# Three stages reordered in an eight-core decoder layer: the first two weight tiles, the memory attention, the last projection

## The chip, the cores and the metric

The kernel runs on the 8 NeuronCores of one Trainium2 chip. Every core executes the same program on its own rotation of the 512 tokens: it computes the first feed-forward network for all 512 tokens and everything after the mixer for its own 64 tokens, so the cores never exchange anything. The metric is the device time of the slowest core in microseconds (us). TensorE is called PE below, its weight loads PEld, VectorE DVE, ScalarE ACT, GpSimd POOL, and the queue that starts nearly all DMAs SP.

## The reference

One decoder layer on x (512 x 1024) with 256 memory tokens, all in float32:

```python
h = x + 0.5 * swiglu_ffn(rms_norm(h, ffn1_norm), ffn1_w_gu, ffn1_w_down)       # D_FF = 2816
h = h + hybrid_mixer(rms_norm(h, mix_norm), ...)        # causal conv (31 taps) || differential attention, then w_out
h = h + memory_cross_attention(rms_norm(h, xattn_norm), rms_norm(mem, mem_norm), w_xq, w_xkv, w_xo)   # 4 heads of 256
h = h + 0.5 * swiglu_ffn(rms_norm(h, ffn2_norm), ffn2_w_gu, ffn2_w_down)
y = rms_norm(h, final_norm)
# swiglu_ffn(x, w_gu, w_down) = (silu(x @ g) * (x @ u)) @ w_down;  rms_norm divides by sqrt(mean(x*x) + 1e-6)
```

## The kernel before

All weights stream from HBM as 94 tiles of 128 x 2048 float32 (1 MB), in the order of `PLAN`: 22 `gu1` tiles (each 128 gate and 128 up columns of the first network) with 12 `down1` tiles (its down projection in six groups, two halves each) between them, then the mixer's tiles, `out`, `xq`, `xk`, `xv`, `xo` (four each, the output projection and the memory attention), 22 `gu2` and 11 `down2` tiles of the second network. SP starts their DMAs in that order, ahead of use, as buffers come free. Every engine runs one hand-written instruction stream, and waits on semaphores; nothing is scheduled automatically, so the order in the code is the order on the engine.

Where all 512 tokens are computed (`gu1`, `down1`, `k`, `v`), each float32 product is made of three passes of rounded parts: weight high part (`w_hi`, a copy that ACT makes), weight low part (`w_lo`, a subtraction that DVE makes after it), and the same split of the activations (`n_hi` on ACT, `n_lo` on DVE). `product` (L1199) issues the three matmuls L1201, L1202 and L1203; a `gu1` tile is 16 products, 48 matmuls of 512 columns. From `out` on the 64 own tokens are the stationary operand and the weights go through as they are (`own_product`, L1208); the result has tokens in rows and is turned back by `fold_rows` (eight small matmuls, L1219 and L1220), which needs ACT's or DVE's copy of the bank into `rows` first.

**The start.** `SP` loads x in four pieces of two chunks and the first weight tile in four pieces, alternating; ACT (from L711) makes `n_hi` of two chunks, `w_hi` of the piece, and squares chunks 1, 2, 3, 5, 6 and 7 of x; DVE (from L1168) makes `n_lo` of two chunks and `w_lo` of the piece; POOL adds the squares up into `ss` (L757), and squares chunks 0 and 4 itself. PE warms up with 14 matmuls of ones (`keep_busy`), then waits for each two chunks in turn. The second tile is one DMA, one copy and one subtraction. After the first tile PE spreads the positions (L1378) and the lambdas (L1380) over partitions and sums `ss` (L1256, `token_sums`); after the first half of the second tile it spreads the root of that sum (L1262, `spread`), without which DVE can't scale any gate (L1007, L1009). The four `gu1` results in flight use PSUM banks 0 to 3, two tiles deep. DVE and ACT work on tile n+2's split first and then on tile n's result, in one queue each.

**Down projection.** `down1` writes four banks (4 to 7), DVE adds them to `hT` (L1032). PE starts a half when all four additions of the half before it are done. In all but the last group a `gu1` tile lies between two halves; in the last one (two chunks only) none does.

**Memory attention.** After the last `xk` tile PE folds units 4 to 7 (`fold_query(2)`, `fold_query(3)`), makes the scores of heads 0 and 1 and of heads 2 and 3 (`x_scores(0)`, `x_scores(1)`, 16 pairs of matmuls between them), turns each pair's probabilities (`x_turn`), and mixes them with the memory (`mix`), all four heads at once. Two rows of idle matmuls (`keep_halves_busy`, 9 and 7) stand ahead of `x_turn(1)` and `mix`. Between scores and turn DVE takes the maximum (L957), ACT the exponential (L537), DVE the reciprocal and a scaled identity (L964).

**The end.** A `down2` tile holds 256 rows of the matrix with all 1024 output columns, so both output banks finish with the last tile. Then both are copied, folded, added to `h_own`, squared, reduced by DVE, summed over partitions by PE, rooted, inverted and applied (L1165), and one DMA stores the output.

## Time and profile before

| | |
|---|---|
| median of 3 runs | 599.86 us (599.39 to 613.11) |
| the profiled execution | 600.94 us |
| its slowest core (core 1), first to last instruction | 599.2 us |
| all eight cores | 594.2 to 599.2 us |
| PE busy | 579.4 us, 97% |
| DVE, ACT, POOL busy | 270.1, 171.8, 116.2 us |
| chain that ended last | PE 93%, DVE 3%, DMA 2%, ACT 1%, issue 1% |
| HBM read | 105.38 MB, 176 GB/s over the span |

The busy time tells what share of the span an engine worked, the chain what the end waited for. With PE at 97% of the span and 93% of the chain, what matters is when PE stands still and at which clock it runs; the other engines matter where PE waits for them. All rows below are of core 1, the slowest, unless a row says otherwise.

### The profile page before, as it was taken

The page shows a single profiled execution, that of the slowest core. Times are in us where ns is not written, and L with a number is a line of the kernel's source. Part 1 is how long each engine was busy: PE and PEld are TensorE (multiplying, and loading weights), DVE is VectorE, ACT ScalarE, POOL GpSimd, SP SyncE. Part 2 cuts the span into 40 slices and gives each one's busy share as a digit, 9 for nine tenths or more (in the row PEclk, how much of TensorE's full clock was granted, in tenths as well). Part 3 has the DMA queues.
Part 4 walks back from the last instruction along what each step waited for, and adds up shares of the span by engine and source line. Part 5 has one row for each costly group of instructions (what it writes and reads, how often), then busy time and mean ns, then how long its engine had stood idle before and what let it go on. Part 6 is the DMA issues. An engine that isn't in the chain of part 4 may idle for free.

```text
span 599.2 us, 7559 instructions; the slowest of 8 cores (594.2 to 599.2 us)
## 1 busy us (share of the span) xinstructions
PE 579.4 (97%) x3250; PEld 426.0 (71%) x3250; DVE 270.1 (45%) x346; ACT 171.8 (29%) x232; POOL 116.2 (19%) x72
## 2 busy tenths in 40 slices
PE   5899999999999999999999999999999999999995
PEld 5578888888888888888888887647867357544442
DVE  2837544445354354354353433892942442132213
ACT  4724322123122222232222311662025332122111
POOL 2689996000000000000000000526810000000000
PEclk7889999999999999999999999999999999999998
DMA  7996223123232232231212322496459999999990
GB/s 198 329 321 215 94 72 140 72 85 126 70 125 86 71 140 71 86 125 70 72 70 71 140 71 91 185 290 212 169 184 341 313 337 342 339 345 322 331 341 21
DMA packets 18164, 106.14 MB, mean 177 GB/s; under 512 B 2769, under 2 KB 3921, under 8 KB 6098
## 3 DMA queue, kind: packets, MB, share of 16 engines
q1 hardware_dynamic: 18128, 105.65, 52.2%
q8 instruction: 26, 0.43, 0.3%
q14 instruction: 8, 0.07, 0.0%
q10 hardware_dynamic: 2, 0.00, 0.0%
HBM read 105.38 MB, written 0.26 MB: 176 GB/s over the span
## 4 chain that ended last, share of the span: by engine, by line
PE 93%; DVE 3%; DMA 2%; ACT 1%; issue 1%; SPq 0%; ACTq 0%
PE bank L1201 22%; PE bank L1202 22%; PE bank L1203 22%; PE bank L1208 15%; PE bank L1219 6%; PE bank L1243 2%; DMA hT<-in_xT 2%; PE bank L1220 1%; DVE n_lo L830 1%; PE bank L1266 1%; PE bank L1267 1%; DVE w_lo L1173 1%; ACT n_hi L466 0%; DVE o_r L826 0%; PE bank L1256 0%
## 5 line engine op out<-in xcount | busy, mean ns | idle before, releaser
L1201 PE MATMUL bank<-n_hi,w_hi 128*128 128x512 f32 x384 | 153.0, 398 | 8.2 <-DVE w_lo L1173 8.2
L1202 PE MATMUL bank<-n_lo,w_hi 128*128 128x512 f32 x384 | 151.6, 395 | 0.0
L1203 PE MATMUL bank<-n_hi,w_lo 128*128 128x512 f32 x384 | 151.3, 394 | 0.0
L814 DVE TENSOR_TENSOR w_lo<-w_raw,w_hi 128x2048 fp32r<-128x2048 f32 (+1 forms) x37 | 83.3, 2255 | 34.2 <-ACT w_hi L456 34.2
L1201 PEld LDWEIGHTS bank<-n_hi,w_hi 128*128 128x128 f32 x384 | 73.2, 191 | 25.7 <-issue 10.2
L456 ACT ACTIVATE w_hi<-w_raw 128x2048 fp32r<-128x2048 f32 (+1 forms) x37 | 68.6, 1860 | 71.2 <-PE bank L1203 68.1
L1203 PEld LDWEIGHTS bank<-n_hi,w_lo 128*128 128x128 f32 x384 | 73.4, 191 | 15.5
L1202 PEld LDWEIGHTS bank<-n_lo,w_hi 128*128 128x128 f32 x384 | 73.4, 191 | 15.3 <-issue 0.2
L1201 PE MATMUL bank<-h_hi,w_hi 128*128 128x512 f32 x176 | 68.7, 390 | 1.7 <-issue 1.7
L1203 PE MATMUL bank<-h_hi,w_lo 128*128 128x512 f32 x176 | 68.5, 389 | 0.0
L1202 PE MATMUL bank<-h_lo,w_hi 128*128 128x512 f32 x176 | 68.5, 389 | 0.0
L1208 PE MATMUL bank<-w_raw,op_a 128*64 128x512 f32 x240 | 55.6, 594 | 0.8 <-DVE op_a L928 0.4
L754 POOL COPY ss<-gate 128x512 f32<-128x512 f32 x1 | 0.6, 612 | 276.8 <-ACT gate L476 276.8
L1009 DVE TENSOR_TENSOR up<-bank,r_bc 128x512 f32<-128x512 f32 x22 | 15.2, 690 | 80.3 <-PE bank L1203 80.3
L1032 DVE SCALAR_TENSOR_TENSOR hT<-bank,hT 128x512 f32<-128x512 f32 x48 | 32.0, 687 | 32.3 <-PE bank L1203 32.3
L584 ACT ACTIVATE h_hi<-hf 128x512 fp32r<-128x512 f32 x22 | 13.9, 632 | 99.7 <-DVE hf L1012 99.7
L1201 PEld LDWEIGHTS bank<-h_hi,w_hi 128*128 128x128 f32 x176 | 33.0, 188 | 9.3 <-issue 2.5
L1203 PEld LDWEIGHTS bank<-h_hi,w_lo 128*128 128x128 f32 x176 | 33.0, 188 | 6.9
L1202 PEld LDWEIGHTS bank<-h_lo,w_hi 128*128 128x128 f32 x176 | 33.0, 188 | 6.8
L582 ACT ACTIVATE gate<-gate 128x512 f32<-128x512 f32 x22 | 13.9, 632 | 74.2 <-DVE gate L1007 74.2
L1208 PEld LDWEIGHTS bank<-w_raw,op_a 128*64 128x64 f32 x240 | 17.9, 137 | 23.9 <-issue 23.8
L806 POOL TENSOR_TENSOR taps_x<-u_win,par 128x992 f32<-128x992 f32 x8 | 24.8, 3129 | 17.8 <-ACT u_win L615 15.0
(214 smaller groups left out, 662.9 us busy)
## 6 DMA issues: line engine op xcount, KB each, us to landing
w_raw<-in_weights SPq DMA_DIRECT2D x94, 1024.0 KB, 13.7
hT<-in_xT SPq DMA_DIRECT2D x4, 512.0 KB, 9.6
w_raw<-in_weights SPq DMA_DIRECT2D x4, 256.0 KB, 9.0
memT_raw<-in_memT SPq DMA_DIRECT2D x1, 1024.0 KB, 23.4
w_raw<-in_weights SPq DMA_DIRECT2D x2, 512.0 KB, 3.6
mem_raw<-in_mem SPq DMA_DIRECT2D x1, 1024.0 KB, 10.6
const<-in_constants SPq DMA_DIRECT2D x1, 416.5 KB, 12.4
out_yT<-y SPq DMA_DIRECT2D x1, 256.0 KB, 2.6
```

Source lines behind the costliest of these rows:

```text
L456: act.activation(w_hi[HI_SLOT[n]][:, 0:w], w_raw[RAW_SLOT[n]][:, 0:w], ACT.Copy).then_inc(w_hi_act, 1)
L582: act.activation(gate[:, i % 2, :], gate[:, i % 2, :], ACT.Silu).then_inc(silu_done, 1)
L584: act.activation(h_hi[:, i % H_SLOTS, :], hf[:, i % 2, :], ACT.Copy).then_inc(h_hi_done, 1)
L806: pool.tensor_tensor(taps_x[m % len(taps_x)][:, :, :], windows, taps, ALU.mult).then_inc(taps_done, 1)
L814: dve.tensor_tensor(w_lo[s][:, 0:w], w_raw[s][:, 0:w], w_hi[HI_SLOT[n]][:, 0:w].bitcast(F32), ALU.subtract).then_inc(w_lo_dve, 1)
L1009: dve.tensor_tensor(up[:, b, :], bank[:, 2 * b + 1, :], r_bc[:, :], ALU.mult).then_inc(up_scaled, 1)
L1032: dve.scalar_tensor_tensor(out=hT[:, c, :], in0=bank[:, 4 + j, :], scalar=0.5, in1=hT[:, c, :], op0=ALU.mult, op1=ALU.add).then_inc(hT_rea ...
L1201: pe.matmul(dst, w[0], x[0], start=first, stop=False)
L1202: pe.matmul(dst, w[0], x[1], start=False, stop=False)
L1203: return pe.matmul(dst, w[1], x[0], start=False, stop=last)
L1208: return pe.matmul(dst[half, :], x, w, start=c < 2, stop=c >= count - 2)
L1219: pe.matmul(dst[0:OWN, :], w[:, 0:OWN], x, start=start, stop=stop)
```

## The change

The diff, cut to its core (the same edit repeated on another engine is left out):

```diff
-    return {"q": 0, "out": 2, "xq": 4, "xv": 6, "xo": 2, "down2": 2}[kind] + b
+    return {"q": 0, "out": 2, "xq": 4, "xv": 4, "xo": 2, "down2": 2}[kind] + b
-MIXED_BANK = (6, 7, 2, 3, 4, 5, 0, 1)
+MIXED_BANK = (4, 5, 6, 7, 0, 1, 2, 3)
-WARM_UP = 14
+WARM_UP = 28
-SQUARED = ((1, 2, 3, 5, 6, 7), tuple(range(DC)))
+SQUARED = (tuple(range(1, DC)), tuple(range(DC)))
...
+        def gu1_banks(i):
+            if i == 2:
+                return 5, 6
+            b = i % 2 if i < 2 else (i + 1) % 2
+            return 2 * b, 2 * b + 1
...
+            for p in range(FIRST):
+                load_piece(1, p)
             for n in range(1, N_TILES):
-                load(n)
-                if n == 1:
+                if n > 1:
+                    load(n)
+                else:
...
-                act.wait_ge(w_first[p] if p < FIRST - 1 else w_landed[0], 16)
-                act.activation(w_hi[0][:, cols], w_raw[0][:, cols], ACT.Copy).then_inc(w_hi_act, 1)
+                first_hi(0, p)
+            for p in range(FIRST):
+                first_hi(1, p)
                 for c in (2 * p, 2 * p + 1):
                     if c in SQUARED[0]:
                         square(0, c)
-            hi_part(1)
...
+                first_lo(0, p)
+            first_lo(1, 0)
+            first_lo(1, 1)
             dve.wait_ge(pos_landed, 16)
...
-            low_part(1)
+            first_lo(1, 2)
+            first_lo(1, 3)
...
-                    if i >= 2:
+                    if i == 2:
+                        pe.wait_ge(ang_ready, 1)
+                    elif i in (3, 4):
+                        pe.wait_ge(gate_scaled, i - 2)
+                        pe.wait_ge(up_scaled, i - 2)
+                    elif i > 4:
...
-                    order = ([(k, j) for k in range(DC) for j in range(2)] if i == 0
+                    order = ([(k, j) for k in range(DC) for j in range(2)] if i < 2
...
+                        if i < 2 and j == 0 and k % 2 == 0:
+                            pe.wait_ge(w_lo_dve, FIRST * i + k // 2 + 1)
+                        if (i, k, j) == (1, 4, 0):
+                            pe.wait_ge(pos_lam_ready, 1)
...
+                        if (i, k, j) == (1, 7, 0):
+                            token_sums(0, 4)
+                        if (i, k, j) == (2, 2, 0):
+                            spread(0, 4)
...
-                    else:
-                        pe.wait_ge(hT_ready, DC * g + HALF * half)
                     pe.wait_ge(h_lo_done, c1)
                     for j in range(HALF):
+                        if (g, half) != (0, 0):
+                            pe.wait_ge(hT_ready, DC * g + HALF * (half - 1) + j + 1)
...
-                    if i:
+                    if i in (1, 2):
                         fold_query(i - 1)
                     if i == 3:
+                        rows_copied("xk", 4)
+                        x_scores(0)
+                        fold_query(2)
                         fold_query(3)
-                        x_scores(0)
+                        x_turn(0)
                         x_scores(1)
-                        x_turn(0)
-                        keep_halves_busy(9, 0)
+                        pe.wait_ge(pT_act, 1)
+                        pe.wait_ge(pT_dve, 1)
+                        mix(0, range(0, 5))
                         x_turn(1)
-                        keep_halves_busy(7, 0)
-                        mix()
+                        mix(0, range(5, 6))
+                        pe.wait_ge(pT_act, 2)
+                        pe.wait_ge(pT_dve, 2)
+                        mix(0, range(6, 8))
+                        mix(1, range(DC))
...
-                    pe.wait_ge(gu_hidden, i + 1)
-                    for b in range(2):
-                        for k in range(2):
-                            c = 2 * i + k
-                            last = own_product(bank[:, rows_bank(("down2", b)), :], c, hid[:, c, :],
-                                               own_cols(n, k * D + b * 4 * P, 4 * P), FC)
+                    for k in range(4):
+                        b, c = divmod(4 * i + k, FC)
+                        if b == 0:
+                            pe.wait_ge(gu_hidden, c // 2 + 1)
+                        if k == 2 and i == 6:
+                            fold_rows("down2", 0)
+                        last = own_product(bank[:, rows_bank(("down2", b)), :], c, hid[:, c, :],
+                                           own_cols(n, k * 4 * P, 4 * P), FC)
                     last.then_inc(w_used, 1)
                     ffn2_fold(FC + i)
                     if i == FC // 2 - 1:
-                        fold_rows("down2", 0)
                         fold_rows("down2", 1)
-                        own_sums(2)
+                        pe.wait_ge(own_parts, 5)
+                        pe.wait_ge(own_sq, 6)
+                        sum_over_partitions(bank[:, 0, 0:OWN], [sq_parts[:, 0, :]] + [squares[:, c, :] for c in range(4, DC)]
+                                            ).then_inc(own_stat, 1)
```

So the second tile comes in four pieces too, with its own semaphores; `mix(p, chunks)` takes one pair of heads and some of the eight chunks; a `down2` tile holds 512 rows of one half of the output columns, so the first half of the output is finished in the sixth tile, and its copy (`i == 5`), fold, addition and squares (`i == 7`) stand in the middle of the stream on every engine. Work is left out nowhere but in the idle matmuls.

ACT's stream at the start, before (`w_hi_141` belongs to the first tile, `w_hi_142` to the second, `gate`, `up`, `hf` and `sq` hold squares of x):

```order
L466 ACTIVATE n_hi<-hT,par 128x512 x2
L718 ACTIVATE w_hi_141<-w_raw_110 128x512
L476 ACTIVATE up<-hT 128x512
L466 ACTIVATE n_hi<-hT,par 128x512 x2
L718 ACTIVATE w_hi_141<-w_raw_110 128x512
L476 ACTIVATE hf<-hT 128x512 x2
L456 ACTIVATE w_hi_142<-w_raw_111 128x2048
```

and now:

```order
L484 ACTIVATE n_hi<-hT,par 128x512 x2
L731 ACTIVATE w_hi_141<-w_raw_110 128x512
L731 ACTIVATE w_hi_142<-w_raw_111 128x512
L494 ACTIVATE gate<-hT 128x512
L731 ACTIVATE w_hi_142<-w_raw_111 128x512
L494 ACTIVATE gate<-hT 128x512
L494 ACTIVATE up<-hT 128x512
L731 ACTIVATE w_hi_142<-w_raw_111 128x512
```

No square stands ahead of the last `w_hi` piece of the first tile any more; all seven stand between and behind the pieces of the second.

DVE's stream in the memory attention, from the last copies of the folded keys on, before (`ISA` is the maximum, `RECIPROCAL` the inverse of the sum of exponentials):

```order
L951 COPY xk<-bank 128x4x64 x2
L957 ISA bank,small<-bank,mem_r 128x256
...
L964 TENSOR_SCALAR xfold<-const,small 128x128
L957 ISA bank,small<-bank,mem_r 128x256
...
L968 TENSOR_SCALAR pT<-bank,small 128x128
...
L964 TENSOR_SCALAR xfold<-const,small 128x128
L968 TENSOR_SCALAR pT<-bank,small 128x128
```

and now:

```order
L981 ISA bank,small<-bank,mem_r 128x256
...
L975 COPY xk<-bank 128x4x64
...
L988 TENSOR_SCALAR xfold<-const,small 128x128
L975 COPY xk<-bank 128x4x64
L992 TENSOR_SCALAR pT<-bank,small 128x128
L981 ISA bank,small<-bank,mem_r 128x256
...
L988 TENSOR_SCALAR xfold<-const,small 128x128
L992 TENSOR_SCALAR pT<-bank,small 128x128
```

The first pair's maximum now stands ahead of the last two key copies, and its probabilities are out before the second pair's maximum.

## Rows read from the trace of the kernel before

**Rows 1.** PE's waits: line, releaser, total us, times, longest.

```profile
PE bank L1201 <- issue: 1.7, 2, 0.8
```

**Rows 2.** Timeline, PE, first two tiles: start, duration, instruction, [idle before].

```profile
1.02 5.51 PE L1321 MATMUL bank<-ones 128*128 128x128 f32 x28 [1.02 <-POOL small L731]
11.82 0.77 PE L1201 MATMUL bank<-n_hi,w_hi 128*128 128x512 f32 x1 [5.29 <-DVE w_lo L1173]
...
25.25 0.47 PE L1201 MATMUL bank<-n_hi,w_hi 128*128 128x512 f32 x1 [2.08 <-DVE w_lo L1173]
...
29.75 1.12 PE L1378 MATMUL bank<-h_own,ones 1*128 1x512 f32 x2
...
32.03 0.47 PE L1201 MATMUL bank<-n_hi,w_hi 128*128 128x512 f32 x1
...
39.20 1.02 PE L1262 MATMUL bank<-sq,ones 128*128 128x512 f32 x2
```

**Rows 3.** Stretches: busy time of the five engines, granted clock, DMA, GB/s.

```profile
26.00:28.00 2.00, 2.00 (x6) 1.57 (x5) 2.00 (x4) 1.98 (x2) 0.24 (x1) 0.50 1.00 315
34.00:36.00 2.00, 2.00 (x6) 1.55 (x5) 0.88 (x1) 0.00 (x0) 1.92 (x2) 0.50 0.98 341
```

**Rows 4.** Timeline, DVE, from the start to the fifth tile's result.

```profile
10.98 0.69 DVE L1173 TENSOR_TENSOR w_lo<-w_raw,w_hi 128x512 fp32r<-128x512 f32 x1 [1.02 <-ACT w_hi L718]
13.17 1.42 DVE L830 SCALAR_TENSOR_TENSOR n_lo<-hT,par,n_hi 128x512 fp32r<-128x512 f32 x2 [1.49 <-ACT n_hi L466]
14.50 0.69 DVE L1173 TENSOR_TENSOR w_lo<-w_raw,w_hi 128x512 fp32r<-128x512 f32 x1
...
19.96 3.48 DVE L830 SCALAR_TENSOR_TENSOR n_lo<-hT,par,n_hi 128x512 fp32r<-128x512 f32 x2
...
47.81 2.28 DVE L814 TENSOR_TENSOR w_lo<-w_raw,w_hi 128x2048 fp32r<-128x2048 f32 x1
...
67.50 0.69 DVE L1009 TENSOR_TENSOR up<-bank,r_bc 128x512 f32<-128x512 f32 x1 [2.81 <-PE bank L1203]
...
78.38 0.69 DVE L1009 TENSOR_TENSOR up<-bank,r_bc 128x512 f32<-128x512 f32 x1 [3.89 <-PE bank L1203]
```

**Rows 5.** Timeline, POOL: its last add of squares, and a later, slow one.

```profile
24.72 1.52 POOL L757 TENSOR_TENSOR ss<-ss,hf 128x512 f32<-128x512 f32 x1 [0.17 <-POOL ss L757]
...
48.67 2.59 POOL L776 TENSOR_TENSOR ang_c<-ang_c,turn_scratch 128x512 f32<-128x512 f32 x1
```

**Rows 6.** Timeline, ACT: the high parts of the last two chunks of x.

```profile
17.48 1.32 ACT L466 ACTIVATE n_hi<-hT,par 128x512 fp32r<-128x512 f32 x2
```

**Rows 7.** Timeline of the memory attention, three engines.

```profile
489.13 1.89 PE L1208 MATMUL bank<-w_raw,op_a 128*64 128x512 f32 x8
...
492.06 0.69 DVE L913 COPY rows<-bank 128x512 f32<-128x512 f32 x1 [1.63 <-PE bank L1220]
...
493.45 1.28 ACT L462 ACT_TABLE_LOAD   x1
...
497.00 0.43 DVE L957 CUSTOM_DVE_ANT_0 bank<-bank,mem_r 128x256 f32<-128x256 f32 x1 [3.03 <-PE bank L1220]
...
498.51 0.29 DVE L964 TENSOR_SCALAR xfold<-const,small 128x128 f32<-128x128 f32 x1
...
500.45 0.43 DVE L957 CUSTOM_DVE_ANT_0 bank<-bank,mem_r 128x256 f32<-128x256 f32 x1 [1.65 <-PE bank L1220]
```

**Rows 8.** Chain that ended last, in order of time: start, duration, what.

```profile
511.68 5.18 PE bank L1208 x48
...
587.84 2.59 PE bank L1208 x12
...
593.35 0.60 DVE sq_parts L936
...
595.43 0.69 DVE y L1165
```

**Rows 9.** The page's 40 slices of 15 us: busy tenths of the DMA engines.

```profile
DMA  7996223123232232231212322496459999999990
```

More of the change, by code:

```diff
@@ L385, in first_piece, with piece_landed @@
             return slice(p * TILE // FIRST, (p + 1) * TILE // FIRST)
+        def piece_landed(n, p):
+            return w_first[n][p] if p < FIRST - 1 else w_landed[n]
         def hi_free(engine, n):
@@ L1321, in keep_busy @@
                     pe.matmul(bank[:, to, 0:P], ones[:, :], ones[:, :], start=True, stop=True)
-            def keep_halves_busy(times, to):
-                for _ in range(times):
-                    halved(bank[:, to, 0:P], ones, ones[:, :], True, True)
             def x_turn(p):
@@ L1331, in x_turn, with mix @@
                 for t in range(MT):
-                    last = halved(bank[:, 6 + t, p * P:(p + 1) * P], xp[:, p, t * P:(t + 1) * P], xfold[:, p, :],
+                    last = halved(bank[:, 2 + t, p * P:(p + 1) * P], xp[:, p, t * P:(t + 1) * P], xfold[:, p, :],
                                   True, True)
                 last.then_inc(xp_turned, 1)
-            def mix():
-                pe.wait_ge(pT_act, 2)
-                pe.wait_ge(pT_dve, 2)
-                for j in range(DC):
+            def mix(p, chunks):
+                heads = slice(p * P, (p + 1) * P)
+                for j in chunks:
                     for t in range(MT):
-                        last = halved(bank[:, MIXED_BANK[j], 0:M], mem_raw[:, t, j * P:(j + 1) * P],
-                                      pT[:, t, :], t == 0, t == MT - 1)
-                    last.then_inc(mm_done, 1)
+                        last = halved(bank[:, MIXED_BANK[j], heads], mem_raw[:, t, j * P:(j + 1) * P],
+                                      pT[:, t, heads], t == 0, t == MT - 1)
+                    if p:
+                        last.then_inc(mm_done, 1)
             def ffn2_fold(step):
@@ L1366, in use @@
                             pe.wait_ge(xg_lo_done, k + 1)
-                            if k % 2 == 0:
-                                pe.wait_ge(w_lo_dve, k // 2 + 1)
-                        last = product(bank[:, 2 * b + j, :], w_cols(n, k * 2 * P + j * P), (n_hi[:, k, :], n_lo[:, k, :]),
+                        if i < 2 and j == 0 and k % 2 == 0:
+                            pe.wait_ge(w_lo_dve, FIRST * i + k // 2 + 1)
+                        if (i, k, j) == (1, 4, 0):
+                            pe.wait_ge(pos_lam_ready, 1)
+                            pe.matmul(bank[:, 5, :], ones[0:1, :], pos_f[:, :], start=True,
+                                      stop=True).then_inc(pos_lam_spread, 1)
+                            pe.wait_ge(pos_lam_ready, 3)
+                            pe.matmul(bank[:, 7, 0:2], ones[0:HD, :], lam_pr[:, :], start=True,
+                                      stop=True).then_inc(pos_lam_spread, 1)
+                        if (i, k, j) == (1, 7, 0):
+                            token_sums(0, 4)
+                        if (i, k, j) == (2, 2, 0):
+                            spread(0, 4)
+                        last = product(bank[:, gu1_banks(i)[j], :], w_cols(n, k * 2 * P + j * P), (n_hi[:, k, :], n_lo[:, k, :]),
                                        k == 0, k == DC - 1)
@@ L1372, in use @@
                             last.then_inc(w_used if j else gate_sum, 1)
-                            if i == 1 and j == 0:
-                                spread(0, 4)
-                    if i == 0:
-                        pe.wait_ge(pos_lam_ready, 1)
-                        pe.matmul(bank[:, 5, :], ones[0:1, :], pos_f[:, :], start=True, stop=True).then_inc(pos_lam_spread, 1)
-                        pe.wait_ge(pos_lam_ready, 3)
-                        pe.matmul(bank[:, 6, 0:2], ones[0:HD, :], lam_pr[:, :], start=True, stop=True).then_inc(pos_lam_spread, 1)
-                        token_sums(0, 4)
                 elif kind == "down1":
@@ L1627, in weight_tiles @@
         elif kind == "down2":
-            t = block_of(w["ffn2_w_down"], c * 2 * P, (c + 1) * 2 * P, (0, D))
+            parts = [divmod(4 * c + k, FC) for k in range(4)]
+            t = np.concatenate([w["ffn2_w_down"][r * P:(r + 1) * P, b * 4 * P:(b + 1) * 4 * P] for b, r in parts], axis=1)
         else:
```

70 lines of the change are left out of this document (40 added, 30 removed).

## The prediction

> **What bounds the kernel now.** I read the page's busy times first: PE is busy for 97% of the span, so the time is PE's work plus its pauses. PE's waits come next, since they say which pauses are left: beside the three for DVE's `w_lo` in the first tile, two stalls that make 1.7 us, with no releaser named [rows 1]. Then the timeline of the first 45 us: the reader sees the first real matmul at 11.82 after a pause of 5.29, one of 2.08 us before 25.25, small matmuls from 29.75 to 32.03 and the spread at 39.20 [rows 2]. Last the stretches with the granted clock, which the waits don't show: it stood at 0.50, the 1.2 GHz level, after the 2.08 us pause and again after the small matmuls [rows 3]. For scale, a full tile of 48 matmuls at the upper level takes 10.88 us (two results of neighbouring tiles, both waiting for PE, at 67.50 and 78.38) [rows 4], or 0.227 us each, and twice that at 0.50.
>
> **The first tiles.** Before, the fourth tile's last matmul is done at about 67.45 [rows 4]. I build the same moment anew for this core.
>
> Ready times: the second piece's `w_lo` starts at 14.50 and takes 0.69 us; it waits for the second x piece, which the change doesn't bring earlier, so PE gets it at 15.34 (0.15 us of signalling, as from 10.98 + 0.69 to 11.82) [rows 2, 4]. From there 36 matmuls of tile one are left, 8.16 us, if DVE keeps ahead. Does it? The third piece is due at 18.1 and the fourth at 20.8. Before, DVE needed 3.48 us for two `n_lo` where 1.42 is the undisturbed price [rows 4], while POOL's adds ran back to back until 26.24 [rows 5]. In the new order ACT makes no square before the first tile's last `w_hi`, so POOL has nothing to add until about 19.6 (the last `n_hi`, two copies, a square), and DVE works at the undisturbed price. Even if ACT ended the last `n_hi` no earlier than before, at 18.80 [rows 6], `n_lo` and `w_lo` would be out at 20.2. So tile one ends at 15.34 + 8.16 = 23.5.
>
> Tile two follows without the one-piece wait. Its pieces meet POOL's adds on DVE: at 1.7 us each, with the position work between them, the last is done at about 27, due at 33. Inside the tile stand the same small matmuls that took 2.28 us (29.75 to 32.03) [rows 2]: end 23.5 + 10.88 + 2.28 = 36.7. They are now split by 18 full matmuls, so I expect no fall of the clock behind them (before, one cost about 1.7 us) [rows 3]. POOL's sum: seven adds of 1.52 us plus 0.17 from 19.6 on end at 31.4 [rows 5]; PE asks at about 34.4. Cover 3 us.
>
> Tile three adds the spread, 1.02 us [rows 2]: 48.6. Here the change costs. The first eviction hangs on the spread, and on both queues the split of tile four stands behind it: from the spread's start at 39.20 to the end of that `w_lo` at 50.09 it took 10.89 us [rows 2, 4]. Now the spread starts at 36.7 + 1.36 = 38.0, the piece is ready at 48.9 and, with signalling, PE starts at 49.1: a new wait of 0.5 us. Behind it DVE has one result and one split per tile, and has time left over for them (it waited 2.81 and 3.89 us for PE at 67.50 and 78.38) [rows 4], so the wait does not return. Tile four ends at 60.0. Gain 67.45 - 60.0 = **7.5 us**.
>
> The warm-up costs or gives a little: 14 more calls take between 2.75 us (half the first 14) and 5.51 [rows 2], so it ends between 9.3 and 12.05. At the upper bound the first product is 0.2 us later. At the lower one, which I take since the burst should leave PE at the upper level, a pause of over 2 us remains before 11.82, as long as the one that ended in 0.50 [rows 2, 3]. The price: the first 12 matmuls at up to 0.45 us, 5.4 instead of 2.7, of which 0.8 was idle anyway: at most 1.9 us, and 0.9 if two thirds of them run slow. Range 0 to 1.9, taken **0.7**, as several cores will escape but the slowest counts.
>
> **Down projection.** The two stalls, 1.7 us together [rows 1], are the last addition of four, waited for before the first bank is written. With one wait per bank the first bank is long free. Gain between 0 (if bank four were as late) and 1.7; three banks of 1.36 us each lie between, so **1.7**.
>
> **Memory attention.** Before: the last `xk` product ends at 489.13 + 1.72 = 490.85, `xv` starts at 511.68 [rows 7, 8]: 20.8 us. New, from 490.85: scores 3.45 (two maxima are 3.45 apart) [rows 7], to 494.30. Two folds of 0.5 (four of them and 0.4 of waiting filled 490.85 to 493.35, 3.45 ahead of the scores' end at 496.8) to 495.3. DVE can copy unit 7 only now, 0.69, then the maximum: 497.00 to 498.80 it took from that to the scaled identity [rows 7], ACT's exponential in it. ACT must copy unit 6 and load its table, 1.28 plus a dummy of 0.2, before that: ready 496.9, about 0.3 after DVE. So the identity is ready at 498.1. PE meanwhile waits 0.3 for unit 6, folds two more and stands still from 496.5 to 498.1: **a new pause of 1.6 us**, queue blocked behind `x_turn(0)`. Then 0.43 turn, 3.45 scores: 502.0. Mixing of the first pair (a chunk streams as many columns as one of the eight steps of the scores, 3.45 / 8 = 0.43, and so does a turn) covers DVE's and ACT's second pass of 1.85 to 0.02 us; 505.9 after eight chunks and the turn, plus 3.45 for the second pair: 509.4. Gain **2.3**. It is 3.4 us of idle matmuls removed, and 1.5 of net new waiting less the old 0.4.
>
> The pause sits among tiny matmuls, and 1.9 of 3.4 us are then without work. Before, 2.08 us of pause brought 0.50 [rows 2, 3]. If the clock falls here, the scores and turn behind it run at half speed: 0 to 1.7 us, taken **1.3**.
>
> SP's next loads wait for the second scores, now 1.8 us later than before; the DMA engines show 9 in every slice from there to the last but one [rows 9], so much is queued ahead, and a later issue costs nothing. At the end all weights are in by 584.2 [rows 9], and the last tile starts at 590.43 - 1.73 = 588.7 [rows 8]. A shift of 2.3 us after the point where DMA runs full (449, the same row) leaves 2.2 of cover.
>
> **The end.** From the last product at 590.43 to `y` at 595.43 are 5.0 us [rows 8]. Out go DVE's last reduce (0.60) and one each of two additions and squares, in come three more pairs in the sum (0.12 each) and, ahead of the last product, 0.47 for the first fold. Between 0 and 0.6, taken **0.3**. The earlier demand for hidden units (twice as fast) is covered: the last unit is needed in tile six, over 2 us after it is made.
>
> **Sum.** 7.5 + 1.7 + 2.3 + 0.3 = 11.8 without falls of the clock; less 0.7 and 1.3 gives 9.8. 599.2 - 9.8 = 589.4 us of span, 589.7 for the slowest core (its data come up to 0.5 us later than on this one). Around the span lay 1.7 us (600.94 - 599.2): 591.4. The profiled execution stood 1.1 above the median of 599.86, so the median should be **590.3**, 1.6% less.
>
> **A rule weighed.** DVE at 1.74 us for an `n_lo` against 0.71 alone [rows 4] shows the two engines in each other's way, and POOL's add of 2.59 against 1.52 [rows 5] shows it in the other direction. The Trainium skill ("SBUF — State Buffer", on the port pair that both share) says that a VectorE operation with two inputs in SBUF and a GpSimd one that reads SBUF exclude each other: the later one stands still until the earlier is through. By that a piece can cost 0.69 + 1.52 = 2.2 instead of 1.7, which puts the second tile's last piece at about 28.5, still before 33; the sum is the same by both.
>
> **Rivals.**
> 1. *Forecast, both falls in part:* 590.3. For it: a pause of this length did it once on this core.
> 2. *The clock holds in both places:* 588.3, by the terms above. For it: the pause in the attention is 1.6, not 2.08. Against it: other work of this kernel lies as thin around the pause (folds of 64 columns).
> 3. *DVE stays slow although POOL is quiet* (something else, DMA writes for one, slows it): the fourth piece comes at 25.25 as before [rows 2], tile one ends 12 matmuls later, at 28.0, which is 4.5 us more: 594.8. Against it: the operations at 13.17 and 14.50 ran undisturbed with DMA just as busy.
> 4. *Slower than before: POOL's sum becomes the bound.* All seven adds now start 8 us later than the first did, and PE's in-order queue stands at the token sum. At 2.59 us each (the slow row [rows 5]) they end at 38.9, 4.5 us after PE asks: 594.8. To eat the whole 9.5 us they would have to take 3.4 each. Nothing shows that.
> 5. *The DMA at the end takes gain back:* the cover is 2.2 us; were the last tiles 3 us later than now, PE would wait 0.8: 591.1.
>
> **How the numbers follow.** Rival 1 has 0.50 (own range 588.6 to 592.5), 2 has 0.23, 3 and 4 together short of slower 0.17, 5 has 0.06, slower 0.04. The range reaches from the good side of rival 2 (587.0, with 1 us of luck in the terms) to rivals 3 and 4 at 594.8. Two per cent, about what can be told from no change, lies at 587.9. That is 0.4 under rival 2, so a little under half of it, and a tail of rival 1 and of the terms, fall beyond: faster 0.20, same 0.77, slower 0.03.
>
> **What would show it.** The first 45 us: no pause of DVE's making after 15.3, tile three's first matmul near 37, a wait of 0.5 before tile four, `n_lo` at 0.7 each. A token sum waiting for POOL would prove rival 4, `n_lo` at 1.7 rival 3. In the attention: one PE pause of about 1.6 before the first turn, and the clock behind it. No 0.83 stalls at the last group. The forecast is wrong if PE waits at any place not named here.

## The result, and the profile after

| | before | after |
|---|---|---|
| median beside each other, 4 runs each | 600.52 us (599.39 to 613.11) | 591.91 us (591.33 to 592.78) |
| ratio to before, 95% interval | | 0.986 (0.9845 to 0.9875) |
| the profiled execution | 600.94 us | 591.45 us |
| its slowest core | 599.2 us (core 1) | 589.7 us (core 7) |
| all eight cores | 594.2 to 599.2 us | 587.0 to 589.7 us |

The time fell by 1.4%, less than the 2% that can be told apart by the bound of the prediction, though its interval lies wholly below 1. In some executions of every kernel here some cores run at a lower granted clock for part of the time; times and ratios below leave those out, and four of the experiments had too few others for a ratio, so they are read from their traces.

The page after, core 7, first the busy times, then the clock's row of the 40 slices:

```profile
PE 575.6 (98%) x3290; PEld 425.9 (72%) x3290; DVE 269.6 (46%) x348; ACT 172.7 (29%) x236; POOL 115.3 (20%) x71
...
PEclk9999999999999999999999999999999999999999
```

PE is busy 3.8 us less than before in a span 9.5 us shorter: part of the gain is work at a higher clock and idle matmuls left out, part is pauses. PE's waits after:

```profile
PE bank L1233 <- DVE w_lo L1196: 2.0, 2, 1.3
PE bank L1251 <- DVE xfold L988: 1.2, 1, 1.2
PE bank L1251 <- ACT rows L509: 1.1, 2, 0.7
PE bank L1251 <- ACT squares L537: 1.1, 1, 1.1
...
PE bank L1233 <- DVE w_lo L838: 0.7, 1, 0.7
PE bank L1294 <- DVE sq L865: 0.7, 1, 0.7
```

The two stalls without a releaser [rows 1] are gone. `xfold` at 1.2 is the pause ahead of the first turn, forecast at 1.6; `w_lo L838` is the forecast wait ahead of tile four. Two things were not forecast: the 2.0 in the first tile, and `sq L865`, a wait for the mixer's spread. By the prediction's own last sign, a wait of PE at a place not named, it was wrong at these two. The places in PE's timeline, to be held against [rows 2]:

```profile
1.02 9.46 PE L1353 MATMUL bank<-ones 128*128 128x128 f32 x56 [1.02 <-POOL small L755]
10.24 0.48 PE L1233 MATMUL bank<-n_hi,w_hi 128*128 128x512 f32 x1
...
13.90 0.47 PE L1233 MATMUL bank<-n_hi,w_hi 128*128 128x512 f32 x1 [0.66 <-DVE w_lo L1196]
...
18.22 0.47 PE L1233 MATMUL bank<-n_hi,w_hi 128*128 128x512 f32 x1 [1.33 <-DVE w_lo L1196]
...
34.90 0.94 PE L1288 MATMUL bank<-ones,ss 128*128 128x1 f32 x8
...
38.57 1.02 PE L1294 MATMUL bank<-sq,ones 128*128 128x512 f32 x2
...
49.88 0.50 PE L1233 MATMUL bank<-n_hi,w_hi 128*128 128x512 f32 x1 [0.73 <-DVE w_lo L838]
```

The first tile ends at 18.22 + 24 x 0.227 = 23.7, the token sum is asked for at 34.90, the spread starts at 38.57, tile four at 49.88: forecast 23.5, 34.4, 38.0 and 49.1. DVE in the same stretch, against [rows 4]:

```profile
16.06 1.42 DVE L854 SCALAR_TENSOR_TENSOR n_lo<-hT,par,n_hi 128x512 fp32r<-128x512 f32 x2 [2.30 <-ACT n_hi L484]
17.39 0.69 DVE L1196 TENSOR_TENSOR w_lo<-w_raw,w_hi 128x512 fp32r<-128x512 f32 x1
18.09 1.41 DVE L854 SCALAR_TENSOR_TENSOR n_lo<-hT,par,n_hi 128x512 fp32r<-128x512 f32 x2
...
31.11 3.21 DVE L838 TENSOR_TENSOR w_lo<-w_raw,w_hi 128x2048 fp32r<-128x2048 f32 x1
...
385.94 7.09 DVE L838 TENSOR_TENSOR w_lo<-w_raw,w_hi 128x2048 fp32r<-128x2048 f32 x3
392.96 0.17 DVE L861 RECIPROCAL small<-small 128x4 f32<-128x4 f32 x1
393.16 0.69 DVE L865 TENSOR_TENSOR sq<-const,small 128x512 f32<-128x512 f32 x1
```

A pair of `n_lo` costs 1.41, not 3.48. The idle 2.30 ahead of 16.06 is ACT's: it had x's third piece only at 15.30, behind 2.27 us of waiting for its DMA. The last three rows are the mixer. There PE's timeline has, for the first time, a pause at the spread:

```profile
394.00 1.10 PE L1294 MATMUL bank<-sq,ones 128*128 128x512 f32 x2 [0.73 <-DVE sq L865]
...
488.13 0.24 PE L1251 MATMUL bank<-const,rows 128*64 128x64 f32 x1 [0.38 <-ACT rows L509]
...
490.53 0.32 PE L1251 MATMUL bank<-xfold,xp 128*64 128x128 f32 x1 [1.23 <-DVE xfold L988]
```

The last two rows are the memory attention. The stretches behind its pause, core 7, show the clock at 1.00, the 2.4 GHz level, and so do all the other cores:

```profile
490.00:492.00 2.00, 1.47 (x18) 1.19 (x20) 1.12 (x4) 0.87 (x3) 0.00 (x0) 1.00 1.03 348
492.00:494.00 2.00, 2.00 (x22) 1.31 (x20) 0.00 (x0) 0.00 (x0) 0.00 (x0) 1.00 0.97 336
```

By stages, slowest core against slowest core, in us. A stage's end is the start of the next one's first product; before, the down projection's stretch ended at 385.04 and `xv` began at 511.51.

| stage | forecast gain | measured |
|---|---|---|
| to the start of tile four (56.41, now 49.88) | 6.8 (7.5 less 0.7 of clock) | 6.5 |
| to the mixer (328.6, now 326.5) | 1.7 | 2.1 |
| mixer to the first key product (19.5, now 20.5) | 0 | -1.0 |
| attention, last `xk` product to `xv` (20.66, now 19.00) | 1.0 (2.3 less 1.3 of clock) | 1.7 |
| rest, with the end | 0.3 | 0.2 |
| sum | 9.8 | 9.5 |

### The profile page after: what moved, and what is told of

It reads as the page before. It is cut to its first block, busy times and chain, and to the rows that moved or that the text cites. A ratio compares the mean times of both kernels' runs of the same rounds, so it can differ in the third digit from the quotient of the medians.

```text
span 589.7 us, 7645 instructions; the slowest of 8 cores (587.0 to 589.7 us)
## 1 busy us (share of the span) xinstructions
PE 575.6 (98%) x3290; PEld 425.9 (72%) x3290; DVE 269.6 (46%) x348; ACT 172.7 (29%) x236; POOL 115.3 (20%) x71
## 4 chain that ended last, share of the span: by engine, by line
PE 88%; DVE 6%; DMA 2%; ACT 2%; issue 1%; SPq 0%; DVEq 0%; ACTq 0%
PE bank L1233 22%; PE bank L1235 22%; PE bank L1234 22%; PE bank L1240 15%; PE bank L1251 5%; DMA hT<-in_xT 2%; DVE n_lo L854 2%; DVE w_lo L838 2%; PE bank L1252 1%; PE bank L1298 1%; PE bank L1299 1%; DVE hT L1056 1%; PE bank L1294 0%; ACT w_hi L474 0%; DVE o_r L850 0%
## 5 line engine op out<-in xcount | busy, mean ns | idle before, releaser
L1233 PE MATMUL bank<-n_hi,w_hi 128*128 128x512 f32 x384 | 151.0, 393 | 2.7 <-DVE w_lo L1196 2.0
L1235 PE MATMUL bank<-n_hi,w_lo 128*128 128x512 f32 x384 | 149.5, 389 | 0.0
L1234 PE MATMUL bank<-n_lo,w_hi 128*128 128x512 f32 x384 | 149.5, 389 | 0.0
L838 DVE TENSOR_TENSOR w_lo<-w_raw,w_hi 128x2048 fp32r<-128x2048 f32 (+1 forms) x36 | 85.8, 2387 | 34.3 <-ACT w_hi L474 34.3
L474 ACT ACTIVATE w_hi<-w_raw 128x2048 fp32r<-128x2048 f32 (+1 forms) x36 | 66.7, 1858 | 70.8 <-PE bank L1235 68.1
L1235 PEld LDWEIGHTS bank<-n_hi,w_lo 128*128 128x128 f32 x384 | 72.1, 188 | 15.2
L1234 PEld LDWEIGHTS bank<-n_lo,w_hi 128*128 128x128 f32 x384 | 72.1, 188 | 15.0 <-issue 0.2
L830 POOL TENSOR_TENSOR taps_x<-u_win,par 128x992 f32<-128x992 f32 x8 | 24.7, 3126 | 17.6 <-ACT u_win L633 14.8
```

What stands on the lines that cost most here:

```text
L474: act.activation(w_hi[HI_SLOT[n]][:, 0:w], w_raw[RAW_SLOT[n]][:, 0:w], ACT.Copy).then_inc(w_hi_act, 1)
L830: pool.tensor_tensor(taps_x[m % len(taps_x)][:, :, :], windows, taps, ALU.mult).then_inc(taps_done, 1)
L838: dve.tensor_tensor(w_lo[s][:, 0:w], w_raw[s][:, 0:w], w_hi[HI_SLOT[n]][:, 0:w].bitcast(F32), ALU.subtract).then_inc(w_lo_dve, 1)
L1233: pe.matmul(dst, w[0], x[0], start=first, stop=False)
L1234: pe.matmul(dst, w[0], x[1], start=False, stop=False)
L1235: return pe.matmul(dst, w[1], x[0], start=False, stop=last)
```

## The experiments

The kernels are the one before with one part of the change, or the changed one with one edit. `start_alone`, `mem_alone`, `bank_alone` and `end_alone` ran on a chip that granted all cores a mean clock of only about 0.90 (the kernel before: 648.56 us there), so only their ratios count. In the other experiments before took 599.2 to 602.3 us.

**The four parts alone.** `start_alone` is the kernel before with all edits of the first tiles, `mem_alone` with those of the attention, `bank_alone` with the waits bank by bank, `end_alone` with the output halves. One line of each:

```diff
+SQUARED = (tuple(range(1, DC)), tuple(range(DC)))              # start_alone
+MIXED_BANK = (4, 5, 6, 7, 0, 1, 2, 3)                          # mem_alone
+                            pe.wait_ge(hT_ready, DC * g + HALF * (half - 1) + j + 1)   # bank_alone
+                        b, c = divmod(4 * i + k, FC)           # end_alone
```

> The kernel before with the edit of the first two tiles alone. Theory (the start carries most of the gain): tile four's first matmul comes 6.7 to 9.3 us earlier than before's 56.6 (49.9 and 47.2 on two cores of the changed kernel), the two 0.83 us stalls of the last group stay, time about 593, 1.2% under before. Rival (the start only shifts data waits, and later stages give the gain): tile four starts earlier, but less than 4 us of it reach the end, time over 596.

> The kernel before with the memory attention's new order alone. Theory: from the last xk product to the first xv product 19.0 us instead of 20.7, a PE pause of 1.2 us ahead of the first turn, clock at the upper level behind it: 1.7 us off, time about 599. Rival (the pause lowers the clock on some core): at half speed behind the pause up to 1.7 us are given back, time 600.5, and the span of that core's attention 20 us or more.

> The kernel before with the bank-by-bank waits of the down projection alone. Theory (part of the gain is given back): the two stalls of 0.83 us go, and 0.7 us of waiting for DVE's diagonal appears at the spread behind the mixer's second gate tile, so that the k tiles start 1.0 us earlier: time 0.9 to 1.0 under before, about 599.6. Rival (both stalls are gained, the wait at the spread comes from something else in the changed kernel): no wait at that spread, 1.7 us off, 598.9.

> The kernel before with the last projection by output halves alone. Theory: the stretch behind the last product is 0.8 us shorter and the stretch to it 0.5 longer (the first fold now lies inside), 0.3 us off in all: 600.2. Rival (the new demand for hidden units or for weights makes PE wait inside the last projection): waits of PE before products of the last tiles, time 1 us and more above before.

| run | time | ratio, 95% interval |
|---|---|---|
| start_alone | 641.87 us | 0.9901 (0.9873 to 0.9929) |
| mem_alone | 644.44 us | 0.9938 (0.9915 to 0.9961) |
| bank_alone | 647.37 us | 0.9964 (0.9937 to 0.999) |
| end_alone | 650.31 us | 1.0021 (1.0001 to 1.0042) |

Three parts gain; the output halves don't, on this chip. `start_alone` gained 1.0% where 1.2 was expected, `mem_alone` 0.6 where 0.3 was. In `bank_alone` the wait at the mixer's spread was expected to appear, and it did not. Waits of `start_alone` and then of `end_alone`:

```profile
PE bank L1229 <- issue: 1.7, 2, 0.8
```

```profile
PE bank L1221 <- ACT rows L491: 1.1, 2, 0.7
PE bank L1221 <- ACT squares L519: 1.1, 1, 1.1
```

The stalls belong to the down projection alone: `bank_alone` is the one of the four without them. The end's two waits (0.7 of the two `rows`, and 1.1) are there with the halves; without, PE waits 0.8 for `rows` and 1.6 for `sq_parts` in their place. In `start_alone` all cores start tile four between 49.0 and 52.0, in the three others between 52.9 and 58.5. The four ratios add up to a loss of time of 1.8%, the whole change brought 1.4%; the intervals allow both, so the sum does not prove that something was given back. Nor does `bank_alone` without its wait, since its clock was lower. The changed kernel's trace shows it: on all eight cores 20.5 us from the mixer's start to the first key product, and 19.5 on all eight before.

**Squares ahead again.** The changed kernel with ACT's squares back inside the first tile's pieces, to bring POOL's adds back beside DVE's `n_lo`.

```diff
             for p in range(FIRST):
                 first_hi(0, p)
-            for p in range(FIRST):
-                first_hi(1, p)
                 for c in (2 * p, 2 * p + 1):
                     if c in SQUARED[0]:
                         square(0, c)
+            for p in range(FIRST):
+                first_hi(1, p)
```

> The changed kernel with ACT's squares back between the pieces of the first tile, all else as changed. Theory (POOL's adds are what slowed DVE): n_lo of the last two x pieces takes 2.6 and 3.5 us a pair again instead of 1.4, the fourth piece comes about 4 us later than the PE could take it, tile four starts 3 to 4 us later: time 3 to 4 us over the changed kernel's. Rival (DMA writes or ACT's reads slowed DVE): n_lo takes 1.4 us a pair as in the changed kernel, and only ACT's 3 us of squares delay the pieces, 1 us or less in the time.

DVE's timeline of its slowest core, 4 (595.7 us), and then POOL's:

```profile
16.41 2.62 DVE L854 SCALAR_TENSOR_TENSOR n_lo<-hT,par,n_hi 128x512 fp32r<-128x512 f32 x2 [0.77 <-ACT n_hi L484]
...
20.65 3.48 DVE L854 SCALAR_TENSOR_TENSOR n_lo<-hT,par,n_hi 128x512 fp32r<-128x512 f32 x2
```

```profile
18.65 1.52 POOL L781 TENSOR_TENSOR ss<-ss,up 128x512 f32<-128x512 f32 x1 [0.17 <-ACT hf L494]
20.35 1.53 POOL L781 TENSOR_TENSOR ss<-ss,hf 128x512 f32<-128x512 f32 x1 [0.17 <-POOL ss L781]
```

The 3.48 of before is back with POOL's adds beside it, PE waits four times in the first tile (0.57, 2.14, 0.51, 2.10), and the cores start tile four between 51.7 and 55.95 instead of 47.2 and 49.9. That is most of the start's gain: the mean start of tile four is 54.6 before, 48.7 in the changed kernel and 53.1 here. ACT's squares themselves cost at most the 0.77 us that DVE waited for `n_hi`; behind that DVE worked without a break. Its times, 594.8 and 597.6 us, are about as expected. Rival 3, that something else slows DVE, falls.

**A shorter warm-up.** The changed kernel with half the ones.

```diff
-WARM_UP = 28
+WARM_UP = 14
```

> The changed kernel with 14 instead of 28 warm-up matmuls. Theory (the longer warm-up keeps the clock up): the pause ahead of the first product grows from 1 us or less to 3 to 5 us, the granted clock falls to the lower level (1.2 GHz) on most cores within the first product pieces, up to 0.9 us are lost there: time 0.5 to 1 over the changed kernel's. Rival (the first pieces wait for data anyway, and the clock doesn't matter there): same time within 0.3 us.

Core 1 of it, PE's first product, and then the stretch around it:

```profile
10.91 0.77 PE L1233 MATMUL bank<-n_hi,w_hi 128*128 128x512 f32 x1 [4.69 <-DVE w_lo L1196]
```

```profile
10.00:12.00 2.00, 1.09 (x3) 0.93 (x4) 0.69 (x1) 0.43 (x2) 0.00 (x0) 0.50 1.16 389
```

The pause before the first product is 3.0 to 5.0 us on seven cores (on core 7 a pause of 3.05 comes before the second piece), and the clock stood at 0.50 in the first tile on all cores but core 2; in the changed kernel on core 5 alone. That the longer warm-up keeps the clock up is shown. What it is worth is not: on six cores (the other two were held at 0.81 from 36 us on) tile four starts at 49.9 on average, against 48.7 over the eight cores of the changed kernel, but four other profiles with the changed kernel's first tiles average 49.0 to 49.8 (`two_orders`, `pause_longer`, `max_early`, `norm_first`). So it is worth between 0.2 and 1.2 us, less than the cores of one profile differ, and its time, 593.0 us, does not settle it.

**The norm first.** The changed kernel with two calls exchanged on DVE ahead of the mixer's spread.

```diff
-                    low_part(AT["v", 0])
                     token_norm(1)
+                    low_part(AT["v", 0])
```

> The changed kernel with DVE's root and diagonal of the mixer's norm ahead of the split of the first v tile. Theory (DVE's queue gives back one of the two removed stalls, 0.73 us at the spread): the wait at the spread is gone, the k tiles start 0.7 us earlier, 0.7 us off in time where the clock is high. Where it is low PE is slower and the wait wasn't there: no gain. Rival (the wait is for POOL's sum or ACT's root): the wait stays at 0.7.

It took 0.9842 (0.9823 to 0.9862) of before, an interval that also holds the changed kernel's 0.986, so the gain is read from the stage. The spread, PE, core 4:

```profile
394.15 1.02 PE L1294 MATMUL bank<-sq,ones 128*128 128x512 f32 x2
```

No wait, on any core, and 19.5 from the mixer's start to the first key product, as before the change, instead of 20.5. So one of the two stalls removed had come back here. DVE works without a break from 371.78 to 393.85 in the changed kernel, 22.1 us. How near the two already were is in the trace before, DVE and PE of core 1:

```profile
400.63 0.69 DVE L841 TENSOR_TENSOR sq<-const,small 128x512 f32<-128x512 f32 x1
```

```profile
401.73 1.02 PE L1262 MATMUL bank<-sq,ones 128*128 128x512 f32 x2
```

DVE was done at 401.32, 0.4 ahead of the spread, 0.15 of it signalling. The second stall, at 379.48, came just when DVE began those 22 us, at 379.30; without it PE comes 1 us sooner to a DVE that ends when it did: PE was moved ahead of DVE's queue and met it. In `bank_alone` DVE takes the same 22.1 us, but PE needs 19.3 us and more from the mixer's start to the spread at the lower clock, and 17.6 in the changed kernel, its wait of 0.7 included: there they don't meet.

**The maximum early.** The changed kernel with the first pair's maximum ahead of DVE's copy of unit 7, and ACT's table load ahead of its copy of unit 6.

```diff
+                    if i == 3:
+                        x_maximum(0)
                     copy_rows("xk", 2 * i + 1, n)
...
-                        x_maximum(0)
-                        xk_copy(2)
                         x_fold(0)
+                        xk_copy(2)
```

> The changed kernel with the first pair's maximum ahead of DVE's copy of key unit 7, and ACT's table load ahead of its copy of unit 6. Theory (the pause before the first turn is made by the queue positions of these two, not by the chain maximum, exponential, identity itself): the pause of 1.2 us ahead of the first turn goes, a wait of 0.3 for the key copies may appear ahead of the second scores: 1.0 us off. Rival (the chain itself is too long): the pause stays over 0.9 us.

0.9863 (0.9847 to 0.988) of before. PE's timeline, core 4, shows the wait of 0.38 and no pause before the turn:

```profile
489.73 0.24 PE L1252 MATMUL bank<-const,rows 128*64 128x64 f32 x1 [0.38 <-ACT rows L509]
...
490.73 0.28 PE L1252 MATMUL bank<-xfold,xp 128*64 128x128 f32 x1
```

From that fold to `xv` it takes 12.96 us, and 14.06 in the changed kernel. The 1.1 us are there on every core, yet the slowest core of this trace, at 590.7, was slow for its first tile (two waits of up to 2.1 us), and the ratio did not move.

**The pause longer.** The changed kernel with twelve small exponentials on ACT behind the table load.

```diff
                         load_table(ACT.Exp)
+                        for m in range(12):
+                            act.activation(small[:, 50 + m:51 + m], eps, ACT.Exp)
```

> The changed kernel with twelve one-column exponentials on ACT ahead of the first pair's exponential, their results unused: some 2.4 us more of PE pause ahead of the first turn, so 3.6 instead of 1.2. Theory (the clock falls behind a long enough pause, also among these small matmuls; 1.2 us is too short): the granted clock falls to the lower level behind the pause on most cores, and the scores of the second pair take up to 1.7 us longer, so the stretch to xv grows by 2.4 plus up to 1.7. Rival (the clock holds in this stretch whatever the pause, and the forecast's price could never be due): it grows by 2.4 only, clock at the upper level on all cores.

The twelve lengthened the pause by 1.12 us only, not by the 2.4 expected. Stretches of core 3; the pause ahead of the turn is now 2.35 us and ends at 491.88:

```profile
490.00:492.00 2.00, 0.12 (x2) 0.13 (x4) 0.63 (x3) 1.84 (x14) 0.00 (x0) 1.00 0.96 315
492.00:494.00 2.00, 2.00 (x16) 1.45 (x18) 0.51 (x2) 0.37 (x1) 0.00 (x0) 0.52 1.07 377
494.00:496.00 2.00, 2.00 (x16) 1.18 (x14) 0.00 (x0) 0.00 (x0) 0.00 (x0) 0.63 0.95 291
```

From the fold to `xv` it is 16.86 us, where the changed kernel has 14.06: 1.12 of longer pause and 1.7 more of scores at half speed. On core 7 the same pause brought no fall (15.18, just the pause). It fell on four cores of eight (1, 2, 3 and 6), not on most. So what the prediction feared of this place is real, at 2.35 us; at 1.23 it happened on no core of any profile.

**The split early, and all three orders.** `split_early` makes tile four's split ahead of tile one's result on ACT and DVE; `best` is that with both exchanges above.

```diff
+ISSUED[0], ISSUED[1] = [2, 3], []
```

> The changed kernel with the split of tile four (ACT's copy, DVE's subtraction) ahead of the first tile's result in both queues. Theory (the wait of 0.2 to 0.8 us before tile four is that split, queued behind the result that the later spread holds up): no wait before tile four on any core, and none before tile five: 0.5 us off, about the resolution of the timing. Rival (DVE then makes the diagonal too late): a wait of 0.3 us or more at the spread in tile three.

> The changed kernel with three edits: the norm's diagonal ahead of the v split, the first pair's maximum and ACT's table load ahead of the key copies, and the split of tile four ahead of tile one's result. Theory: 1.0 us at the mixer's spread, 1.1 us ahead of the first turn (both seen in traces of the single edits) and up to 0.5 us before tile four add up to 2.5 us, ratio to the kernel before 0.982 where the changed kernel has 0.986. Rival (one wait only moves to the next): less than 1.2 us of it reach the end, ratio 0.984 or more.

`split_early` removed the wait ahead of tile four on all cores; its cores took 587.3 to 590.1 us, and its times of 591.9 and 593.8 us show no gain. `best` took 0.986 (0.9835 to 0.9885) of before, nothing beyond the changed kernel, although all three pauses were gone from its trace. Four of its cores ended at 584.8 to 586.5, the others at up to 591.4. Core 0, the slowest: PE's waits, POOL's adds, and DVE beside them:

```profile
PE bank L1290 <- POOL ss L782: 2.9, 1, 2.9
```

```profile
29.32 3.31 POOL L782 TENSOR_TENSOR ss<-ss,hf 128x512 f32<-128x512 f32 x1 [0.17 <-POOL ss L782]
32.79 3.19 POOL L782 TENSOR_TENSOR ss<-ss,sq 128x512 f32<-128x512 f32 x1 [0.17 <-POOL ss L782]
```

```profile
29.20 2.28 DVE L839 TENSOR_TENSOR w_lo<-w_raw,w_hi 128x2048 fp32r<-128x2048 f32 x1
32.57 2.29 DVE L839 TENSOR_TENSOR w_lo<-w_raw,w_hi 128x2048 fp32r<-128x2048 f32 x1 [1.09 <-ACT w_hi L475]
```

An add that starts just behind DVE's 2.28 us subtraction takes 3.2 to 3.3 us: the rest of the subtraction and its own 1.3. The second subtraction is the one that was moved early. It kept the last add until 35.98, and PE, which had asked at 33.15, waited 2.89 us, and then found its clock at 0.50:

```profile
36.00:38.00 2.00, 1.96 (x9) 1.97 (x10) 0.00 (x0) 0.06 (x1) 1.92 (x2) 0.52 1.13 291
38.00:40.00 2.00, 2.00 (x5) 1.56 (x6) 1.11 (x2) 0.20 (x1) 1.83 (x3) 0.50 0.92 278
```

It is the same on cores 5 and 7 (waits of 3.40 and 2.80). On core 2 the fall came in the first tile, behind a pause of 2.93. `split_early` alone had one slow last add, of 3.17 on core 0, that ended at 33.26, just before PE asked at 33.57.

The early split isn't the whole cause. Core 7 of `max_early`, where the split stands as in the changed kernel, POOL and then PE:

```profile
29.43 3.12 POOL L781 TENSOR_TENSOR ss<-ss,hf 128x512 f32<-128x512 f32 x1 [0.17 <-POOL ss L781]
```

```profile
34.03 0.72 PE L1289 MATMUL bank<-ones,ss 128*128 128x1 f32 x5 [1.88 <-POOL ss L781]
```

Here only the first subtraction slows an add, the last but one, and behind the 1.88 us the clock stood at 0.50 from 35 to 38. Core 3 of `pause_longer` shows the same. All cores that wait for POOL by more than 0.2 us had their first tile done early, at 20.6 to 21.8; not every core that early waits. The second subtraction, moved early, makes the wait of 1.46 to 1.88 one of 2.8 to 3.4.

**Two orders.** `best` without the early split: only the norm first and the maximum early.

> The changed kernel with only the two exchanged orders: the token norm of the mixer ahead of the fourth low part on VectorE, and the first pair's maximum ahead of the copy of key unit 7 with ScalarE's table load ahead of unit 6. Theory (the two pauses are real, each worth what it took from every core when it was removed alone, 1.0 and 1.1 us, and the clock falls of the run that combined all three orders came with the third one, the early split of the fourth tile): the pauses at the spread and before the first turn are gone on all cores, all cores start tile four at 47.2 to 49.9 as in the changed kernel with the wait of 0.7 still there, the slowest core's span is 587.6 (589.7 less 2.1), the time 589.4 us, ratio to before about 0.981, and below the 0.986 of the changed kernel. Rival (the slowest core is set by where the clock happens to fall in the first 45 us, not by these pauses): one or two cores start tile four 2 to 4 us late again, their span stays at 589 to 591 us, and the ratio stays at 0.984 to 0.987.

0.9842 (0.9817 to 0.9867) of before, and the slowest core of its trace at 588.3 us; all eight at 585.4 to 588.3. The pauses at the spread and ahead of the turn are gone on all cores: 19.5 us from the mixer's start to the first key product, 12.96 from the fold to `xv`. Waits of core 3, the slowest, 1.4 us below the changed kernel's slowest:

```profile
PE bank L1234 <- DVE w_lo L1197: 2.6, 1, 2.6
PE bank L1252 <- ACT rows L509: 1.1, 2, 0.7
```

It is slowest for the 2.6, a late first piece, behind which its clock stood at 0.50 from about 12 to 15 and tile four started at 50.41. So both readings hold in part: the stages give the 2.1 us to every core, and the first tile's luck takes 0.7 of it back. The ratio lies where the rival put it, and by intervals this kernel can't be told from the changed one; by the stages it is the better. No core of this trace waited for POOL, but none had its first tile done before 21.5 either, so it does not show that the two orders alone are safe from that wait.

## Why the prediction came out where it did

The profiled execution was forecast at 591.4 and took 591.45, its slowest core 589.7 as forecast; the median, forecast at 590.3, is 591.9. The step that made 591.4 into 590.3 failed: the profiled execution stood 1.1 above the median of three runs before, but a fourth run put the median at 600.52, 0.4 below it, and after the change the profiled one is the lower by 0.5. Step by step the agreement is less good than the sum, since two misses cancelled. By the clock it was the second rival that came about on seven of eight cores, the slowest among them, priced at 588.3; that the forecast's time stands nonetheless is luck.

- **The start: right in size, in part by another way.** The term was 7.5, less 0.7 of clock; 6.5 was measured. The 7.5 sets an end with signalling, 67.45, against one without; from start to start of tile four it is 56.41 less 49.1, 7.3. Of the missing 0.8 none is clock on core 7: PE was 0.2 late at the end of tile one, 0.5 at the token sum, 0.6 at the spread and 0.8 at tile four. The mechanism, `n_lo` at the undisturbed price once POOL is quiet, is shown by `squares_ahead`. The step "the second x piece, which the change doesn't bring earlier" at 15.34 failed: it was usable at 13.90 on core 7 and at 12.77 on core 1. On core 7 the third piece of x landed late instead, and cost a wait of 1.33 that I hadn't named. Both are arrival times of DMAs, and I had taken those of one core: in the changed kernel ACT starts the high part of the third piece at 11.18 on core 0 and at 15.30 on core 7.
- **The new wait ahead of tile four: right.** 0.5 forecast, 0.73 measured, from spread to tile 11.3 us instead of the 11.0 (10.89 and signalling) carried over.
- **The clock at the start: a single core.** Only core 5 paused long enough before its first product, 2.13 us, and its stretches from 12 to about 16 stood at 0.50. It ended at 589.6, beside the slowest. In each of the six experiments with the same warm-up and first tile one to three cores fell in that tile. `warm14` shows that the longer warm-up saves most cores the fall.
- **POOL's sum (rival 4): I dismissed the wrong case.** The cover of 3 us was computed with adds of 1.52, and the rival with all seven at 2.59, or at 3.4 to eat the whole gain (3.3 by its own figures), "nothing shows that". What happens is one add at 3.1 to 3.3, behind a wide subtraction of DVE. On core 0 of the changed kernel it did cost 1.46 us of waiting for POOL, hidden behind slower cores; in `best` its wait of 2.9 is on the slowest core. The Trainium skill ("SBUF — State Buffer", the rule weighed before) has the mechanism: operations of the two engines exclude each other. The rows agree in both directions, since DVE's 3.21 at 31.11 is its 2.28 and the 1.0 that POOL's add at 30.87 still had to go. I had priced it only for DVE and only with 512 columns.
- **The down projection: right there, wrong behind it.** Forecast 1.7, measured 2.1 to the mixer. The 0.4 on top is how a stall was counted. Core 1 before:

```profile
379.48 0.47 PE L1201 MATMUL bank<-h_hi,w_hi 128*128 128x512 f32 x1 [0.83 <-issue]
```

  The matmul ahead of it started at 378.26, so 1.22 us lie between two starts where 0.23 is usual, and the one behind follows 0.31 later: each stall of 0.83 costs 1.07, two of them 2.1. But PE came earlier to a DVE that works 22 us without a break, and lost 1.0, again 0.73 of waiting and 0.3 around it. The step that failed is the one not made: what is late next. `norm_first` shows it. Half the term was lost, and the row that would have told is DVE's, between the last additions and the spread.
- **The attention: the pause in its place but shorter, the clock wrong.** Forecast gain 2.3 without a fall; measured 1.7. The waits were forecast at 0.3 and 1.6 and measured 0.38 and 1.23. The breakdown behind the 2.3 doesn't add up: 3.4 of idle matmuls less 1.5 of net waiting is 1.9. Of the 0.6 missing, 0.4 lie behind the pause, where turns, scores and mixing took 11.66 instead of 11.3, and 0.2 in the stretch before, 20.66 and not 20.83. The fall, taken at 1.3, didn't come on any core. It was judged by the one row at 2.08, and the pause was 1.23. `pause_longer` shows the fall at 2.35, on half the cores. The 1.3 that was not lost here and the 1.0 lost at the mixer cancelled, and that is why the sum stands.
- **The end: right, and small.** Forecast 0.3. From the last product to the span's end it is 8.0 instead of 8.8 us; the first fold, now in the seventh of the eleven tiles, costs 0.6 of it. `end_alone` lies between no change and 0.4% slower.
- **DMA at the end (rival 5):** on no core of the changed kernel does PE wait for a weight's DMA, so the cover held.

## What to carry to other kernels

A stall that is removed brings PE earlier to every engine that it meets later: before booking the gain, look for the next place where another engine has been busy without a break, and compare its end with PE's new arrival. Where one engine's long operation and another's short ones share memory, what matters is not how many there are but whether a long one lies across the last short one that somebody waits for; moving a split early, where DVE has room, can do just that. And with eight cores, take a pause out of every core's stream first where it is the same on all; what depends on the arrival of data is better given slack than fitted to one trace.

## What the runs showed that was not expected

- The pause after which the clock stands at 0.50 has no sharp edge in these traces. The shortest with a fall behind it are 1.85 us (core 0 of the kernel before, at 16.80) and 1.88 (core 7 of `max_early`, cores 3 and 6 of `pause_longer`); but there was none behind 2.35 in the attention on cores 0, 4, 5 and 7, nor at the start behind 2.37 (core 6 of `norm_first`) and 3.55 (core 1 of `split_early`). Behind 1.23 no core fell.
- The two engines hold each other up in both directions, with the numbers above: POOL's 1.3 us add takes 3.1 to 3.3 behind DVE's 2.3 us subtraction, and DVE's takes 3.21 behind the add.
- One chip granted a mean clock of 0.89 to 0.91 on all eight cores to the same kernel that had 0.99 on others, 648.56 against 600.52 us; waits that exist at full clock, as the one at the spread, are absent there.
